# First mixer of a fused two-block kernel: one job behind the weighing, the value compression's weights in their own place, two copies moved on ScalarE

## The chip, the cores and the metric

The kernel runs on one core of a Trainium2 chip. The metric is the device time of one execution in microseconds (us). TensorE is PE, its weight load PEld, VectorE is DVE, ScalarE is ACT, GpSimd is POOL, SyncE is SP. Everything below happens between 42 and 165 us of an execution that takes a little over a millisecond; the rest of the program is untouched.

## What is computed

Two transformer blocks on 256 tokens of width 1024: two layers (each a mixer and a gated feed-forward net) and then a third with another mixer. The change sits in the first mixer, `mixer_ab`: eight heads of a sparse attention (compressed, selected and window branch) and eight heads of sliding-window attention with sinks, on one projection.

```python
def mixer_ab(h, w_in, w_out, cmp_wk, cmp_wv, cmp_pe, sinks, rel_table):
    proj = h @ w_in                      # queries, keys, values, gates
    o_a = nsa_attention(...)             # see below
    o_b = swa_sink_attention(...)        # softmax with a sink logit, window of 128
    return jnp.concatenate([o_a, o_b], axis=-1) @ w_out

# of nsa_attention: 15 windows of 32 positions, stride 16, per key/value group
kc = jnp.einsum('bnlgd,lde->bnge', k_cmp[:, gidx] + cmp_pe[:, None, :], cmp_wk)
vc = jnp.einsum('bnlgd,lde->bnge', v_cmp[:, gidx] + cmp_pe[:, None, :], cmp_wv)
p_cmp = masked_softmax(q·kc * scale + bias, dist >= 0)
o_cmp = p_cmp @ vc
# o = gates · (o_cmp, o_sel, o_win); with 256 tokens all blocks are selected
```

Beside it the modulation vectors `c @ mod_w` are built: each "job" multiplies 128 rows of a modulation matrix (1024 columns) by one column of `c` and adds it to an accumulator.

## The kernel before, in words

Every matrix product runs as three fp32r products of a high and a low part. The weights come in 512 KB units through a ring of six buffers (`raw`): SP loads a unit (`load_unit`, L650), ACT copies its high part (`split_high`, L810, into `wH`), DVE subtracts to get the low part (`split_low`, L1276, into `wL`), and PE multiplies (`three`, L1990 to L1992). Each buffer is free for the next load when its low part is made.

The mixer is an order written out by hand, the same 15 steps `s` on SP, ACT, DVE and PE. Each engine runs its own list in order; they meet at semaphores only. `AB_FILL[s]` says which projection or output unit PE multiplies in step `s`. In a step `s` (for 1 to 11) the engines do:

- PE: scores of two score tiles `2s`, `2s+1` (L2332, L2335); a unit (`ab_project` or, from step 9, `ab_out`); transposes of the probabilities of step `s-1` (`ab_turn`, L2347, which wait for `weighed_first` and `weighed`); values times probabilities of step `s-2` (`ab_pv`, L2364, L2367). From step 9 the first transpose stands ahead of the unit, the second behind it.
- DVE: weighing of step `s-1` (`ab_weigh`: L1639 or L1645 is its first instruction, L1651 its last); the low part of a finished feature tile (L1657); negated biased scores of the two tiles (`ab_neg`, L1629 and L1631); low parts of the next weight unit; the jobs (`do_job`, L627 or L629) up to `ab_jobs(s)`, which are two in most steps and one in steps 3, 6 and 10.
- ACT: copies of transposed probabilities (`ab_take_pt`, L1025); its half of the weighing (L1018); high part of a feature tile (L1034); high part of the next unit (L810); exponentials (`ab_exp`, L1005); copy of the projection (L884).
- SP: a load of a unit and loads of jobs. Job buffers are two (`modbuf[:, 0]` and `[:, 1]`), so the load of job n+2 is issued once job n is done.

The compressed branch is laid between: `compress` (L2266) in step 0 for keys (128 matmuls, L2277) and in step 1 for values (128 matmuls, L2280), `vrep` (L2448) in step 2, its scores (L2427) in step 3, its softmax on DVE in steps 3 and 4. In step 5 PE transposes the compressed probabilities (L2455), ACT copies them (`pcT`, L1084), and `ab_turn(2s-1)` of that step waits for that copy, since both use bank 3.

The weights of `compress` lie in `cw`, a view of `otok`, 1 MB in all, first for keys (L703), then for values (L714). So the load for the values waits until the key compression has read `cw`.

Of the kernel before, what the change touches and what calls it, by code (L numbers as in the profile page):

```python
# [168 lines left out]
def build_program(nc, A):  # L169
    with ExitStack() as ctx:  # L170
        def sb(name, shape, dt=F32):
            return ctx.enter_context(nc.sbuf_tensor(name, shape, dt))
# [12 lines left out]
        acc0 = sb("acc0", [P, MW])  # L185
        proj = sb("proj", [P, 13, S])
        acc1 = proj[:, :, :].rearrange("p a b -> p (a b)")[:, 0:MW]
        vt = sb("vt", [P, QT, 5, P])
        strips = sb("strips", [P, 8, S, 2])
        wst = strips[:, 0:2, :, :].rearrange("p a s j -> p (a s j)").rearrange("p (h c) -> p h c", h=H)  # L190
# [445 lines left out]
        def _(sp):  # L636
# [67 lines left out]
            for p in range(8, 12):  # L704
                load_unit(p)
            jobs_upto(JOBS_END["start"] + 2)
            for p in range(12, 14):
                load_unit(p)
            for s in range(AB_STEPS):
                if s == 1:  # L710

                    sp.wait_ge(misc_psum, misc["cmpk"] + 1)
                    for g in range(G):
                        sp.dma_start(cw[g * HD:(g + 1) * HD], A["cmp_w"][1]).then_inc(cw_landed, 16)  # L714
                if s == 6:
                    sp.dma_start(con[:, CONST_FIRST:], A["consts"][:, CONST_FIRST:]).then_inc(con_landed, 16)
                for e in AB_FILL[s]:
                    load_unit(e + RING)
                jobs_upto(ab_jobs(s))
# [68 lines left out]
        def _(act):  # L788
# [274 lines left out]
            for s in range(AB_STEPS):  # L1063
                if 2 <= s <= 9:
                    ab_take_pt(2 * s - 4)
                if 2 <= s <= 13:
                    ab_take_pt(2 * s - 3)
                if 1 <= s <= 12:
                    ab_weigh(s - 1)
                for f in range(8):  # L1070
                    if AB_FT_STEP[f] == s - 1:
                        ab_features_high(f)
                if 9 <= s <= 12:
                    ab_take_pt(2 * s - 2)
                split_upto(ab_split(s))
                if s < 12:
                    ab_exp(2 * s)
                    ab_exp(2 * s + 1)
                if s == 3:
                    act.wait_ge(cmp_sub, 1)  # L1080
                    nc.scalar.activation(cp, cs, ACT.Exp, scale=-1.0).then_inc(cmp_exp, 1)
                if s == 5:
                    act.wait_ge(pcT_psum, 1)
                    nc.scalar.activation(pcT, bank[3][:, 0:S].rearrange("p (q n) -> p q n", q=QT),  # L1084
                                         ACT.Copy).then_inc(pcT_ready, 1)
                for e in AB_FILL[s]:
                    if e < 16:
                        ab_take(e)
# [169 lines left out]
        def _(dve):  # L1258
# [417 lines left out]
            for s in range(AB_STEPS):  # L1676
                if 1 <= s <= 12:
                    ab_weigh(s - 1)
                for f in range(8):
                    if AB_FT_STEP[f] == s - 1:  # L1680
                        ab_features_low(f)
                if s < 12:
                    ab_neg(2 * s)
                    ab_neg(2 * s + 1)
                if s == 1:
                    take("cmpk")
                    dve.wait_ge(kc_zero, 1)
                    link(V.tensor_copy(kc[0:HD, 0, 0:NCMP], bank[7][0:HD, 0:NCMP]))
                    taken(V.tensor_copy(kc[HD:P, 1, 0:NCMP], bank[6][HD:P, 0:NCMP]))
                if s == 2:  # L1690
                    take("cmpv")
                    link(V.tensor_copy(vcs[0:NCMP, 0:HD], bank[7][0:NCMP, 0:HD]))
                    taken(V.tensor_copy(vcs[0:NCMP, HD:P], bank[6][0:NCMP, 0:HD]))
                split_upto(ab_split(s))
                if s == 2:
                    take("vrep")
                    rep = bank[7][:, 0:P].rearrange("p (g d) -> p g d", g=G)
                    for t in range(4):
                        hm = bcast(const("headmask").rearrange("p (g t) -> p t g", g=G)[:, t].unsqueeze(2), [P, G, HD])
                        ins = V.tensor_tensor(vcb(t).rearrange("p (g d) -> p g d", g=G), rep, hm, ALU.mult)  # L1700
                    taken(ins)
                if s == 3:
                    take("cscore")
                    for q in range(QT):
                        dst = cs[:, q * P:(q + 1) * P].rearrange("p (g t n) -> p g t n", g=G, n=16)
                        src = bank[7][:, q * P:(q + 1) * P].rearrange("p (t g n) -> p g t n", g=G, n=16)
                        bias = bc[:, q].rearrange("p n (g t) -> p g t n", g=G)
                        ins = V.tensor_tensor(dst, src, bias, ALU.add)
                        taken(ins) if q == QT - 1 else link(ins)
                    dve.wait_ge(misc_taken, misc["cscore"] + 1)  # L1710
                    s3 = cs.rearrange("p (r n) -> p r n", n=16)
                    link(V.tensor_reduce(cm[:, 0, :], s3, AX, ALU.min))
                    V.tensor_tensor(s3, s3, bcast(cm[:, 0, :].unsqueeze(2), [P, 16, 16]),
                                    ALU.subtract).then_inc(cmp_sub, 1)
                if s == 4:
                    dve.wait_ge(cmp_exp, 1)
                    p3 = cp.rearrange("p (r n) -> p r n", n=16)
                    link(V.tensor_reduce(cm[:, 1, :], p3, AX, ALU.add))
                    link(V.reciprocal(cm[:, 2, :], cm[:, 1, :]))
                    link(V.tensor_tensor(rg[:, :, :], cm[:, 2, :].rearrange("p (q h) -> p h q", q=QT),  # L1720
                                         bcast(const("rowvalid").unsqueeze(1), [P, H, QT]), ALU.mult))
                    link(V.tensor_tensor(rg[:, :, :], rg[:, :, :],
                                         gt[:, :, :].rearrange("p q (h j) -> p j h q", j=3)[:, 0], ALU.mult))
                    for q in range(QT):
                        pq = cp[:, q * P:(q + 1) * P].rearrange("p (h n) -> p h n", n=16)
                        last = V.tensor_tensor(pq, pq, bcast(rg[:, :, q:q + 1], [P, H, 16]), ALU.mult)
                    last.then_inc(cmp_weighed, 1)
                jobs_upto(ab_jobs(s))
            split_upto(29)
            mod_take("modA1")  # L1730
            norm_b(0, 0, 1, "modG0", BASE["f0"])
# [249 lines left out]
        def _(pe):  # L1981
# [283 lines left out]

            def compress(name, n):  # L2266

                pe.wait_ge(cw_landed, 32 * (n + 1))
                pe.wait_ge(kpe_ready, n + 1)
                misc_free(name)  # L2270
                win = pt[:, n, :].rearrange("p (l n) -> p l n", n=16)
                for l in range(CLEN):
                    for g in range(G):
                        r = slice(g * HD, (g + 1) * HD)
                        w, x_ = cw[r, l, :], win[r, l, 0:NCMP]
                        if n == 0:
                            last = mm(bank[7 - g][r, 0:NCMP], w, x_, start=(l == 0), stop=(l == CLEN - 1),  # L2277
                                      skip_group_check=True)
# [550 lines left out]
```

## Time and profile before

| | us |
|---|---|
| median of three timed runs | 1046.67 |
| lowest and highest | 1045.31, 1047.26 |
| profiled execution, its own time | 1044.85 |
| span of its trace | 1043.1 |
| PE busy in the span | 994.2 (95%) |
| DVE busy | 793.6 (76%) |
| ACT busy | 560.4 (54%) |

The trace covers 1043.1 of the profiled execution's 1044.85 us. Times within it are counted from the span's start. Matmuls overlap, so a busy PE is not a PE at its peak; idle time in brackets in a timeline says how long the engine had stood still before an instruction, and which instruction it had waited for.

### The profile page before, as it was taken

How to read it: one execution, taken by the hardware profiler on the slowest of the kernel's cores; microseconds unless marked ns; L12 is line 12 of the kernel's file. 1: busy time of each engine (PE TensorE's matmuls, PEld its weight loads, DVE VectorE, ACT ScalarE, POOL GpSimd, SP SyncE). 2: the span in 40 equal slices, each digit the busy share in tenths (PEclk: the TensorE clock that was granted, in tenths of full speed). 3: DMA queues.
4: the chain of work that ended last, by engine and by line, in shares of the span. 5: the costliest groups of instructions: out<-in, count | busy, mean ns of one | idle time of the engine just before them, and what ended most of it. 6: DMA issues, size and time to landing. Idle time of an engine off the chain costs nothing. (4 is left out here: it accounts for less than half of the span.)

```text
span 1043.1 us, 21347 instructions
## 1 busy us (share of the span) xinstructions
PE 994.2 (95%) x8118; PEld 959.4 (92%) x8118; DVE 793.6 (76%) x1320; ACT 560.4 (54%) x1126; POOL 4.6 (0%) x14
## 2 busy tenths in 40 slices
PE   6999989999999999999999999999998999999995
PEld 5997768899999999989899999998988989999995
DVE  4757875798888777888778888877766758777775
ACT  2444764544444456564454444446656456776664
POOL 0100000000000000000000000000000000000000
PEclk9998998999999999999999999999998999999999
DMA  9967767288888665832648888775612325455531
GB/s 356 344 206 226 248 220 265 88 328 309 301 301 304 248 252 174 300 118 74 230 181 304 304 301 302 284 263 177 246 66 74 126 98 182 181 186 187 188 144 42
DMA packets 62409, 227.59 MB, mean 218 GB/s; under 512 B 7010, under 2 KB 7266, under 8 KB 61956
## 3 DMA queue, kind: packets, MB, share of 16 engines
q1 hardware_dynamic: 61556, 224.02, 59.7%
q0 software_dynamic: 640, 2.10, 0.8%
q8 instruction: 47, 0.77, 0.3%
q10 hardware_dynamic: 144, 0.52, 0.1%
q14 instruction: 22, 0.18, 0.1%
HBM read 225.04 MB, written 1.57 MB: 217 GB/s over the span
## 5 line engine op out<-in xcount | busy, mean ns | idle before, releaser
L1990 PE MATMUL bank<-hH,wH 128*128 128x258 f32 (+1 forms) x1544 | 444.5, 288 | 11.1 <-DVE hL L1341 8.1
L1991 PE MATMUL bank<-hL,wH 128*128 128x258 f32 (+1 forms) x1544 | 438.2, 284 | 0.0
L1992 PE MATMUL bank<-hH,wL 128*128 128x258 f32 (+1 forms) x1544 | 436.6, 283 | 0.0
L1276 DVE TENSOR_TENSOR wL<-raw,wH 128x1024 fp32r<-128x1024 f32 x270 | 328.1, 1221 | 44.7 <-ACT wH L810 43.5
L1990 PEld LDWEIGHTS bank<-hH,wH 128*128 128x128 f32 x1544 | 292.7, 190 | 19.2 <-issue 10.6
L810 ACT ACTIVATE wH<-raw 128x1024 fp32r<-128x1024 f32 x270 | 276.6, 1047 | 43.5 <-PE bank L1992 25.1
L1992 PEld LDWEIGHTS bank<-hH,wL 128*128 128x128 f32 x1544 | 293.9, 190 | 0.0
L1991 PEld LDWEIGHTS bank<-hL,wH 128*128 128x128 f32 x1544 | 293.4, 190 | 0.4
L1990 PE MATMUL bank<-aH,wH 128*128 128x256 f32 x592 | 170.6, 288 | 3.0 <-DVE wL L1276 3.0
L1991 PE MATMUL bank<-aL,wH 128*128 128x256 f32 x592 | 169.7, 287 | 0.0
L1992 PE MATMUL bank<-aH,wL 128*128 128x256 f32 x592 | 169.6, 287 | 0.0
L1990 PEld LDWEIGHTS bank<-aH,wH 128*128 128x128 f32 x592 | 115.9, 196 | 4.2 <-DVE wL L1276 3.2
L1991 PEld LDWEIGHTS bank<-aL,wH 128*128 128x128 f32 x592 | 115.9, 196 | 0.0
L1992 PEld LDWEIGHTS bank<-aH,wL 128*128 128x128 f32 x592 | 115.7, 195 | 0.0
L930 ACT ACTIVATE fcol<-bank 128x1 f32<-128x1 f32 x132 | 15.2, 166 | 136.5 <-PE bank L1992 136.4
L1508 DVE TENSOR_TENSOR sn<-bank,rstd 128x256 f32<-128x256 f32 x44 | 18.7, 425 | 51.7 <-ACT fcol L930 51.7
L962 ACT ACTIVATE aH<-sn 128x256 fp32r<-128x256 f32 x66 | 27.5, 417 | 48.9 <-PE bank L1992 25.0
L629 DVE SCALAR_TENSOR_TENSOR acc<-modbuf,par,acc 128x1024 f32<-128x1024 f32 x28 | 35.9, 1281 | 10.0 <-DMA modbuf<-in_mod_w 9.2
L1528 DVE SCALAR_TENSOR_TENSOR pr<-sq,par,pr 128x255 f32<-128x255 f32 x44 | 19.4, 481 | 29.9 <-ACT pr L948 29.9
L935 ACT ACTIVATE sn<-sn,fcol 128x256 f32<-128x256 f32 x44 | 22.4, 510 | 28.2 <-DVE sn L1508 28.2
L856 ACT ACTIVATE hH<-x,sc 128x256 fp32r<-128x256 f32 x40 | 18.6, 502 | 23.8 <-DVE x L1385 17.2
L944 ACT ACTIVATE sq<-sq,fcol 128x256 f32<-128x256 f32 x44 | 20.1, 503 | 21.0 <-DVE sq L1519 21.0
(351 smaller groups left out, 1144.0 us busy)
## 6 DMA issues: line engine op xcount, KB each, us to landing
raw<-in_weights SPq DMA_DIRECT2D x270, 512.0 KB, 4.6
modbuf<-in_mod_w SPq DMA_DIRECT2D x69, 512.0 KB, 6.1
modbuf<-in_w_ada SPq DMA_DIRECT2D x36, 512.0 KB, 6.2
strips<-in_mod_w SPq DMA_DIRECT2D x16, 512.0 KB, 7.1
strips<-in_w_ada SPq DMA_DIRECT2D x12, 512.0 KB, 6.9
strips<-bias_table POOLq DMA_DIRECT2D x8, 256.0 KB, 7.2
otok<-in_cmp_w SPq DMA_DIRECT2D x4, 512.0 KB, 8.7
raw<-in_mod_w SPq DMA_DIRECT2D x2, 512.0 KB, 5.0
```

What stands on the lines that cost most here:

```text
L629: ops.scalar_tensor_tensor(out=dst, in0=src, scalar=cc[:, k:k + 1], in1=dst, op0=ALU.mult, op1=ALU.add).then_inc(mod_used, 1)
L810: nc.scalar.activation(wH[:, slot, :], raw[:, slot, :], ACT.Copy).then_inc(hi_ready[c], 1)
L856: nc.scalar.activation(hH[:, k, 0:S], x[:, k, :], ACT.Copy, scale=sc1[:, a, k:k + 1]).then_inc(hH_ready, 1)
L935: nc.scalar.activation(sn[:, t % 2, 0:S], sn[:, t % 2, 0:S], ACT.Silu, bias=fcol[:, t % 2, 0:1]).then_inc(silu_ready, 1)
L944: last = nc.scalar.activation(z, z, ACT.Identity, bias=fcol[:, t % 2, n:n + 1])
L962: nc.scalar.activation(aH[:, t % 2, :], sn[:, t % 2, S:2 * S], ACT.Copy).then_inc(aH_ready, 1)
L1276: V.tensor_tensor(wL[:, slot, :], raw[:, slot, :], wH[:, slot, :].bitcast(F32), ALU.subtract).then_inc(lo_ready[c], 1)
L1508: V.tensor_tensor(sn[:, t % 2, 0:S], gate_bank[:, 0:S], rstd[:, :], ALU.mult).then_inc(g_scaled, 1)
L1528: chain.inc(V.scalar_tensor_tensor(out=dst[:, 1:S], in0=z[:, 0:S - 1], scalar=row[:, 4 * n:4 * n + 1], in1=dst[:, 1:S], op0=ALU.mult, op1= ...
L1990: mm(out, lhs_h, rhs_h, start=start, stop=False, skip_group_check=True)
L1991: mm(out, lhs_h, rhs_l, start=False, stop=False, skip_group_check=True)
L1992: return mm(out, lhs_l, rhs_h, start=False, stop=stop, skip_group_check=True)
```

## The change

Four edits, all in the first mixer.

1. The value compression's weights get a place of their own: half in tiles 9 to 12 of `proj` (where `hot_cmp` lies until the `bc` matmuls L2402 have read it), half in the last third of `acc0` (first written by the seventeenth job of the mixer, in step 9). SP loads them in four pieces of 256 KB behind the first two job loads and ahead of units 12 and 13, after a wait for the `bc` matmuls; the wait for the key compression and the two loads in step 1 are gone.
2. On DVE one job of a step stands behind the weighing of that step instead of ahead of it, in steps that have two. Steps with one job keep it at their end.
3. On ACT, in step 5, the copy `pcT` stands ahead of the high part and the exponentials instead of behind them, with its wait for PE's transposes.
4. On ACT, in steps 9 to 12, the high part of the next unit stands ahead of `ab_take_pt(2 * s - 2)` instead of behind it.

```diff
@@ allocation
+        cw_values = [t.rearrange("p (l e) -> p l e", e=HD)
+                     for t in (proj[:, 9:13, :].rearrange("p a s -> p (a s)"), acc0[:, 2 * D:3 * D])]
@@ SP
             jobs_upto(JOBS_END["start"] + 2)
+            sp.wait_ge(misc_psum, misc["bc"] + 1)
+            for n in range(2):
+                for g in range(G):
+                    sp.dma_start(cw_values[n][g * HD:(g + 1) * HD],
+                                 A["cmp_w"][1][:, n * CLEN // 2:(n + 1) * CLEN // 2]).then_inc(cw_landed, 16)
             for p in range(12, 14):
                 load_unit(p)
             for s in range(AB_STEPS):
-                if s == 1:
-
-                    sp.wait_ge(misc_psum, misc["cmpk"] + 1)
-                    for g in range(G):
-                        sp.dma_start(cw[g * HD:(g + 1) * HD], A["cmp_w"][1]).then_inc(cw_landed, 16)
@@ ACT
                 if 1 <= s <= 12:
                     ab_weigh(s - 1)
+                if s == 5:
+                    act.wait_ge(pcT_psum, 1)
+                    nc.scalar.activation(pcT, bank[3][:, 0:S].rearrange("p (q n) -> p q n", q=QT),
+                                         ACT.Copy).then_inc(pcT_ready, 1)
                 for f in range(8):
                     if AB_FT_STEP[f] == s - 1:
                         ab_features_high(f)
+                split_upto(ab_split(s))
                 if 9 <= s <= 12:
                     ab_take_pt(2 * s - 2)
-                split_upto(ab_split(s))
                 if s < 12:
                     ab_exp(2 * s)
                     ab_exp(2 * s + 1)
...
-                if s == 5:
-                    act.wait_ge(pcT_psum, 1)
-                    nc.scalar.activation(pcT, bank[3][:, 0:S].rearrange("p (q n) -> p q n", q=QT),
-                                         ACT.Copy).then_inc(pcT_ready, 1)
@@ DVE
                 if 1 <= s <= 12:
                     ab_weigh(s - 1)
+                    jobs_upto(ab_jobs(s - 1))
...
-                jobs_upto(ab_jobs(s))
+                jobs_upto(min(ab_jobs(s), ab_jobs(s - 1) + 1) if 1 <= s <= 11 else ab_jobs(s))
@@ PE, compress
-                pe.wait_ge(cw_landed, 32 * (n + 1))
+                pe.wait_ge(cw_landed, 32 if n == 0 else 96)
...
-                        w, x_ = cw[r, l, :], win[r, l, 0:NCMP]
+                        w = cw[r, l, :] if n == 0 else cw_values[2 * l // CLEN][r, l % (CLEN // 2), :]
+                        x_ = win[r, l, 0:NCMP]
```

## Rows read from the trace of the kernel before

**Rows 1.** The page, part 2: granted TensorE clock in 40 slices of 26.1 us.
```profile
PEclk9998998999999999999999999999998999999999
```

**Rows 2.** Windows: length; busy PE, PEld, DVE, ACT, POOL; granted clock, DMA share, GB/s.
```profile
100.00:134.00 34.00, 31.54 (x252) 25.40 (x248) 30.90 (x88) 26.30 (x85) 0.00 (x0) 0.96 0.70 242
134.00:180.00 46.00, 39.97 (x295) 35.23 (x292) 32.14 (x68) 25.08 (x64) 0.00 (x0) 0.89 0.67 235
```

**Rows 3.** Waits of PE, 76 to 162: total, times, longest.
```profile
PE bank L2347 <- ACT pr L1018: 2.7, 3, 1.8
```

**Rows 4.** Timeline of PE: start, length, line, operation, idle time before it.
```profile
84.25 3.75 PE L2280 MATMUL bank<-otok,pt 64*15 64x64 f32 x128 [0.93 <-DMA otok<-in_cmp_w]
...
93.23 0.48 PE L2448 MATMUL bank<-vcs,con 15*128 15x128 f32 x2 [0.51 <-DVE vcs L1693]
...
98.46 0.88 PE L2347 MATMUL bank<-con,pr 128*128 128x128 f32 x6 [0.39 <-ACT pr L1018]
...
113.98 0.55 PE L2347 MATMUL bank<-con,pr 128*128 128x128 f32 x3 [2.46 <-ACT pt L1084]
...
136.05 0.55 PE L2347 MATMUL bank<-con,pr 128*128 128x128 f32 x3 [1.82 <-ACT pr L1018]
...
149.89 0.54 PE L2347 MATMUL bank<-con,pr 128*128 128x128 f32 x3 [0.47 <-ACT pr L1018]
...
157.99 0.90 PE L2347 MATMUL bank<-con,sq 128*128 128x128 f32 x3 [2.73 <-ACT sq L1018]
```

**Rows 5.** Timeline of SP, its DMA issues: start, length, line.
```profile
54.38 7.07 SPq L650 DMA_DIRECT2D raw<-in_weights  x3
76.92 1.11 SPq L714 DMA_DIRECT2D otok<-in_cmp_w  x2
```

**Rows 6.** The `bc` matmuls: count, ns min/median/max, first and last start.
```profile
L2402 PE MATMUL bank<-par,proj x16: 190/276/276, 48.6 to 50.2; 128*128 128x32 f32 x16
```

**Rows 7.** Windows of 2 us, columns as in rows 2.
```profile
70.00:72.00 2.00, 2.00 (x19) 2.00 (x18) 2.00 (x8) 1.70 (x8) 0.00 (x0) 1.00 0.00 0
112.00:114.00 2.00, 0.02 (x1) 0.02 (x1) 2.00 (x2) 2.00 (x10) 0.00 (x0) 1.00 0.84 291
138.00:140.00 2.00, 2.00 (x11) 2.00 (x11) 0.87 (x1) 2.00 (x7) 0.00 (x0) 0.50 0.91 348
162.00:164.00 2.00, 2.00 (x12) 2.00 (x11) 1.82 (x2) 1.09 (x2) 0.00 (x0) 0.50 0.68 268
```

**Rows 8.** Timeline of ACT, columns as in rows 4.
```profile
70.31 0.40 ACT L1005 ACTIVATE pr<-sn,nm 128x128 f32<-128x128 f32 x1 [0.86 <-DVE nm L1631]
...
110.26 0.70 ACT L1018 ACTIVATE pr<-pr,sm 128x128 f32<-128x128 f32 x2 [2.24 <-DVE sm L1641]
...
113.56 0.36 ACT L1084 ACTIVATE pt<-bank 128x256 f32<-128x256 f32 x1
...
151.93 0.49 ACT L1025 ACTIVATE pt<-bank 128x384 f32<-128x384 f32 x1 [1.54 <-PE bank L2367]
...
157.53 0.69 ACT L1018 ACTIVATE sq<-sq,sm 128x128 f32<-128x128 f32 x2 [1.67 <-DVE sm L1646]
```

**Rows 9.** Timeline of DVE, columns as in rows 4.
```profile
87.96 2.67 DVE L629 SCALAR_TENSOR_TENSOR acc<-modbuf,par,acc 128x1024 f32<-128x1024 f32 x2 [6.72 <-DMA modbuf<-in_mod_w]
...
94.24 0.47 DVE L1700 TENSOR_TENSOR sn<-bank,con 128x128 f32<-128x128 f32 x2
...
115.42 1.28 DVE L629 SCALAR_TENSOR_TENSOR acc<-modbuf,par,acc 128x1024 f32<-128x1024 f32 x1 [1.06 <-DMA modbuf<-in_mod_w]
...
118.03 0.42 DVE L1657 TENSOR_TENSOR aL<-bank,aH 128x256 fp32r<-128x256 f32 x1 [0.38 <-ACT aH L1034]
...
153.40 1.22 DVE L1276 TENSOR_TENSOR wL<-raw,wH 128x1024 fp32r<-128x1024 f32 x1 [1.20 <-ACT wH L810]
...
157.13 0.16 DVE L1645 TENSOR_TENSOR sm<-sm,sinkx 128x4 f32<-128x4 f32 x1
```

**Rows 10.** Job loads (L660) issued from 84 to 160.
```profile
DMA to landing us min/median/max: 3.3/3.9/6.3
```

## The prediction, written before the changed kernel ran

> **What bounds the kernel now.** I read the page first. PE is busy for 95% of the span, and its clock is at full speed but for a few slices, among them the fourth and the seventh, in which the first mixer lies [rows 1]. So a saving has to be PE's idle time or PE's slow time in that mixer. Then the windows of the stage [rows 2]. From 100 to 134 us DVE is busy 30.90 of 34 us, PE 31.54: two lists of nearly the same length, and where PE stands still it may be DVE that is late. From 134 to 180 PE is busy 39.97 of 46, at a granted clock of 0.89. The chip grants two levels, 2.4 and 1.2 GHz, so 0.89 is 0.22 x 46 = 10 us at the lower one, which cost 5 us. Third, PE's waits by releaser: the transposes L2347 wait for ACT's half of the weighing three times, 2.7 us in all, 1.8 the longest [rows 3]. Last the timelines, for the places. PE's idle times that the edits touch are 0.93 (value compression waits for its weights), 0.51 (`vrep` waits for `vcs`), 0.39 (transposes of step 3), 2.46 (step 5, waits for the copy `pcT`), 1.82 (step 9), 0.47 (step 11) and 2.73 (step 12) [rows 4]. Together they are 9.31 us, the most that idle time can give.
>
> **Edit 1, the weights.** Removed: a wait of SP for the key compression and two loads, issued at 76.92 [rows 5]. They land behind 83.3, where PE is ready for them, hence the 0.93. Added: a wait of SP for the `bc` matmuls, which start for the last time at 50.2 [rows 6], and four issues. Two issues took 1.11 us [rows 5], so I take 2.2 for four. Queued behind them on SP are units 12 and 13, and the first of these went out at 54.38, because it waited for a ring buffer. 50.5 + 2.2 = 52.7 lies ahead of that, so the issues cost nothing. If this cover were gone, unit 12 would start up to 2.2 us later. The megabyte itself now stands ahead of units 12 to 14 in a busy queue. From 70 to 72 the DMA engines moved nothing [rows 7], so the queue has room. At the 242 to 348 GB/s of later windows [rows 2, 7] 1 MB is 3 to 4.3 us, by which unit 12 is late. ACT takes unit 12 just ahead of the exponentials of step 0, where it now waits 0.86 us for DVE [rows 8]. At most some 3 us of delay reach these exponentials, and PE transposes them only behind the value compression, which ended at 84.25 + 3.75 = 88.0. Cost nothing, bounds 0 and 0.5. The value compression starts 0.93 earlier.
>
> The larger effect is behind SP's removed wait. The loads of the next two jobs stood behind it, and DVE stood still for 6.72 us, to 87.96, then did two jobs and only then weighed step 1 [rows 9]. Now these loads go out when the first two jobs are done, in step 0, ahead of the 76.92 of the old issue. Job loads took 3.3 to 6.3 us to land in the later stretch [rows 10]. DVE asks at 87.96 - 6.72 = 81.2; at the very worst they land at 76.9 + 6.3 = 83.2, so DVE's wait is 0 to 2 us, and I take 0. DVE is done with both jobs and the weighing (under 4 us) when PE's next scores come. Then `vcs` is no longer late and the 0.51 goes. PE reaches `vrep` 0.93 + 0.51 = 1.44 earlier, at 91.8. DVE multiplies its result when the matmuls end, at 91.8 + 0.48 = 92.3, against 94.24 [rows 9]: DVE leads by 1.9 us from there.
>
> **Edit 2, the job behind the weighing.** A job is 1.28 us, two in a row 2.67 [rows 9]. The weighing that PE waits for comes 1.28 us earlier against DVE's own list, and nothing else on DVE moves against that list, since the job still stands ahead of feature parts and scores. Step 3: PE's wait of 0.39 needs DVE and ACT 0.39 + 1.44 = 1.83 earlier, and they are 1.9 + 1.28 earlier. It goes, PE leads by 1.83. Behind the weighing the job also covers the 0.38 us for which DVE waits for ACT's feature part [rows 9], in the two steps (6 and 8) that have both. The later job load now has a later user: the wait of 1.06 at 115.42 [rows 9] mostly goes. Bounds 0 to 1.06, I take 1.06, because the two loads no longer go out back to back, and their users lie further apart too.
>
> **Edit 3, `pcT`.** PE's 2.46 ended with a copy of 0.36 us that began at 113.56 behind a weight copy and four exponentials [rows 8]. Ahead of them, it runs while PE does the three transposes that lie between, whose like took 0.55 [rows 4], so the 2.46 goes: bounds 1.9 and 2.46, I take 2.46. PE leads by 4.29. The price is a new wait in ACT's list. Behind it are unit 16's high part and the exponentials of step 5. ACT's weighing of step 4 began at 110.26 and took 0.7 [rows 8]; with DVE's lead of 1.9 + 1.28 ACT is done with it at 107.8. PE's two transposes were over near 113.98 - 2.46 - 0.5 = 111.0, now at 109.2. So ACT loses 1.4, and DVE, which needs the high part behind it, about 0.6 (between 0 and 1.4). The exponentials ended at 113.56 and now end about 1.2 earlier, while PE comes 4.3 earlier; but PE asks for their transposes only behind the scores and the whole unit of step 6. That unit is the cover; without it up to 1.4 would be lost.
>
> **Step 9, where DVE decides.** DVE's lead there is 1.9 - 0.6 + 1.06 + 2 x 0.38 = 3.1, and 1.28 for the job that it does behind the weighing: 4.4. PE's lead is 4.29, and it had 1.82 to wait. So the transposes at 136.05 come 4.4 earlier, and 1.7 of the 1.82 stays. What is late next is again the weighing.
>
> **Edit 4, the high part ahead of a copy.** DVE waited 1.20 us for ACT's high part at 153.40, and ACT had stood idle 1.54 before the copy that it put first [rows 8, 9]. The high part goes into that idle time. Its inputs are old: unit 22 has had its buffers free since step 9. The copy is delayed by nothing that PE asks for before its next unit ends. Step 11: between 0 and 0.47, I take 0.3. Step 12: the weighing at 157.13 comes 1.20 + 1.28 earlier, but ACT is free for its half only 1.67 earlier than 157.53 [rows 8]. The 2.73 shrinks by 1.67.
>
> Idle time saved: 4.4 + 0.3 + 1.67 = 6.4 us.
>
> **The clock.** PE was granted 0.50 in 138 to 140, behind the idle 1.82, and in 162 to 164, behind the idle 2.73; but full speed in 112 to 114, in which it did nothing [rows 4, 7]. So idle time is followed by a fall in some places, not in all. Step 9 keeps its wait, and I leave its fall. In step 12 the wait shrinks to 1.1, and of the 5 us that slow matmuls cost between 134 and 180 I take 1.7 as saved: bounds 0 and 5. The Trainium skill, "TensorE: Matmul & The Clock Gate", section "Why this matters for your kernels", advises to avoid mid-kernel drops by keeping idle gaps under a limit, which lies above every gap of this stretch. By that rule the shorter waits would not change the clock at all; the trace speaks against it, since falls follow the 1.82 and the 2.73.
>
> 6.4 + 1.7 = 8.1. I take off 0.4 for new small waits at margins that I put under 1 us (in steps 7 to 9 PE, 4.3 ahead, follows closely behind DVE, 3 ahead). Forecast: 7.7 us less. The profiled execution would go from 1044.85 (span 1043.1 and 1.75 around it) to 1037.2. The median of the timed runs lies 1.8 above the profiled one, so 1046.67 - 7.7 = 1039.0.
>
> **Rivals.** *The clock gives nothing and a lead is returned.* The falls stay in number and length, so 6.4 - 0.4 = 6.0 is left: 1040.7. If the job loads do not come earlier, the 1.06 is missing in step 9 too: 1041.7. For it: the falls do not go by idle time alone [rows 7]. *The falls go.* All 5 us of 134 to 180 come back, and the one of 100 to 134 (0.96 granted, 2.7 us at the lower level, 1.4 lost [rows 2]): 6.0 + 6.4 = 12.4, 1034.3. Against it: step 9 keeps a wait of 1.7. *DVE is the bound throughout.* With 30.90 busy of 34, if `vrep` and the new wait of ACT take DVE's lead away, PE's gains of steps 1 to 5 are returned at step 9 and only the job's 1.28 is left: 1045.4, no measurable change. It needs DVE's lead of 1.9 to vanish; it decides when DVE's new idle time exceeds 1.8 us there. *Slower.* The value compression, transposes and scores now follow each other without the idle 0.93 and 0.51, but also without a weight unit between; if such a run of small matmuls is followed by the lower clock, as PE's granted clock was below full in the fourth slice of the span, which begins right behind the key compression [rows 1], each us at 1.2 GHz costs 0.5. It decides when more than 12 us come on top of what is slow now; to be slower by 0.2% it takes 17, and then the time is 1048.8. Nothing in the rows comes near that.
>
> **How the numbers follow.** Forecast (1037.5 to 1040.5): 0.42. No clock, or a lead returned (1040.5 to 1043.5): 0.27. More falls gone (1033.5 to 1037.5): 0.18. DVE bound, no change: 0.08. Slower: 0.05. A measurement of this kernel can tell 0.2%, 2.1 us, from no change. So faster 0.87, same 0.08, slower 0.05. The range 1034.5 to 1043.5 leaves out the last two cases (0.13) and the end of the third.
>
> **What would show it.** Right: no DMA wait at L2280, no 6.72 on DVE; no wait at the transposes behind L1084's copy; a wait of 1.5 to 1.9 left at step 9 and near 1.1 at step 12; ACT idle before L1084. Wrong: a wait for scores (L2335) on DVE's side that grows, exponentials late in step 6, a job load that DVE waits for in most steps, or a lower granted clock in 84 to 100 or 137 to 141.

## The result, and the profile after

| | before | after |
|---|---|---|
| median, us | 1046.51 (4 runs) | 1030.97 (4 runs) |
| lowest and highest | 1045.31, 1047.26 | 1029.80, 1035.35 |
| profiled execution, its own time | 1044.85 | 1030.14 |
| span of its trace | 1043.1 | 1028.3 |
| mean granted clock of that span | 0.985 | 0.994 |
| PE / DVE / ACT busy | 994.2 / 793.6 / 560.4 | 985.0 / 792.2 / 559.5 |

The ratio is 0.986, 95% interval 0.9829 to 0.9891. A second batch of four runs of the same changed kernel gave 1034.08 (0.9881, 0.9853 to 0.991). So the change takes 12.6 to 15.5 us (each batch against the runs of before beside it), where 7.7 was forecast; the first median lies 8 us below the forecast and 3.5 below the range, the second 0.4 below the range.

In the changed kernel line numbers are higher by 2 on ACT and DVE and by 4 on PE: L2351 are the transposes (L2347 before), L2368 is values times probabilities (L2364), L2281 and L2284 are the key and the value compression, L2459 the transposes for `pcT`, L1074 its copy, L812 and L1278 high and low part, L631 the job.

The clock of the page, in 40 slices of 25.7 us, after:

```profile
PEclk9999999999999999999999999999999999999998
```

The two slices below nine tenths in the first mixer [rows 1] are gone. PE's waits from 76 to 158 us, after (what it waits for; total, times, longest):

```profile
PE bank L2351 <- ACT pr L1020: 2.0, 1, 2.0
PE bank L2368 <- DVE hL L1659: 1.2, 2, 0.6
PE bank L2351 <- ACT sq L1020: 0.9, 1, 0.9
PE bank L2368 <- DVE aL L1659: 0.2, 1, 0.2
```

These are 4.3 us. The same view of before, from 76 to 162, sums to 10.3 (with the 2.7 for `pr` of [rows 3]). Idle time saved: 6.0 us. What is left is a wait of 2.0 in step 9 and one of 0.9 in step 12 (1.82 and 2.73 before [rows 4]), and two short ones for DVE's low part of the features.

PE in the timeline, after (start, length, operation; idle time before it in brackets, here none):

```profile
80.30 1.96 PE L2284 MATMUL bank<-proj,pt 64*15 64x64 f32 x64
82.09 1.95 PE L2284 MATMUL bank<-acc,pt 64*15 64x64 f32 x64
...
104.15 0.38 PE L2459 MATMUL bank<-con,rstd 128*128 128x128 f32 x2
```

The value compression starts at 80.30 instead of 84.25 [rows 4], with no wait for a load. That is 3.95 earlier, of which only 0.93 is idle time. The rest shows in the windows (length; busy PE, PEld, DVE, ACT, POOL; granted clock, DMA share, GB/s). Before:

```profile
76.00:100.00 24.00, 22.18 (x268) 19.00 (x268) 14.31 (x47) 9.14 (x30) 0.00 (x0) 0.86 0.69 213
100.00:133.00 33.00, 30.54 (x242) 24.74 (x240) 30.00 (x87) 25.36 (x82) 0.00 (x0) 0.96 0.71 246
133.00:181.00 48.00, 41.97 (x310) 36.66 (x306) 33.73 (x70) 26.62 (x68) 0.00 (x0) 0.89 0.67 236
```

After, with about the same work in the three windows together (812 matmul records against 820):

```profile
76.00:100.00 24.00, 24.00 (x310) 20.72 (x309) 20.80 (x70) 15.16 (x48) 0.00 (x0) 1.00 0.59 197
100.00:124.50 24.50, 24.29 (x198) 19.55 (x194) 23.22 (x69) 19.26 (x61) 0.00 (x0) 1.00 0.74 254
124.50:168.00 43.50, 39.14 (x304) 34.64 (x304) 34.81 (x71) 27.87 (x75) 0.00 (x0) 0.96 0.78 275
129.00:133.00 4.00, 4.00 (x22) 4.00 (x22) 3.93 (x15) 2.69 (x11) 0.00 (x0) 0.57 0.89 311
```

A granted clock of 0.86 over 24 us is 0.14 x 24 = 3.4 us lost. By the same reckoning before lost 3.4 + 1.3 + 5.3 = 10.0 us in these stretches, and after 0 + 0 + 1.7. In this pair of executions the clock gave back more than the idle time. Below, a "fall" is a stretch in which the granted clock is 0.50, the lower level. Short windows show where the falls are. Before: 75.6 to 82.5 (from the end of the key compression on, which runs from 72.5 to 76.9), 99.5 to 102.9 (step 3), 137.1 to 140.5 (behind the wait of step 9), 157.6 to 164.4 (around that of step 12), 6.8 us at 803 and 4.9 us at the end. After: 129.2 to 132.7, behind the wait of 2.0, and 8.2 us in all from 1013 on.

One profiled execution says little of the clock, since the falls vary. But every timed run lists its span and its mean granted clock. I split each: "full" is span x clock, "lost" is span x (1 - clock), the most that the low level can have cost. It also counts low clock while PE has little to do: from 1036 to 1042 the clock of before is 0.68, but PE is busy for 0.21 us. The clock has three digits, so one run is good to 0.5 us, a mean to less. Over the four chips used, the means of before differ by 0.5 in full and 0.8 in lost, so rows can be compared across chips to about 1 us. Means:

| kernel | runs | median | ratio to before, interval | full | lost |
|---|---|---|---|---|---|
| before, four chips | 79 | 1046.9 | | 1030.0 | 15.1 |
| after, both batches | 8 | 1030.97, 1034.08 | 0.986, 0.9881 | 1022.4 | 8.5 |
| edit 1 alone | 10 | 1043.12 | 0.9964, .9943 to .9986 | 1028.3 | 13.3 |
| edit 2 alone | 12 | 1043.62 | 0.997, .9952 to .9988 | 1028.4 | 13.5 |
| edit 4 alone | 10 | 1046.92 | 0.9997, .9978 to 1.0016 | 1027.5 | 17.1 |
| without edit 1 | 4 | 1037.2 | 0.9929, .9907 to .9952 | 1025.3 | 10.4 |
| without edit 2 | 10 | 1042.73 | 0.9961, .9948 to .9973 | 1025.5 | 15.6 |
| without edit 3 | 4 | 1034.96 | 0.9883, .9854 to .9911 | 1024.3 | 9.3 |
| without edit 4 | 4 | 1034.91 | 0.989, .9856 to .9925 | 1025.2 | 8.5 |
| before, waits filled | 12 | 1043.68 | 0.9977, .9962 to .9992 | 1033.3 | 8.7 |
| without edit 2, waits filled | 6 | 1039.08 | 0.9932, .9913 to .995 | 1027.4 | 9.3 |
| after, waits filled | 4 | 1032.33 | 0.9855, .9831 to .9879 | 1023.0 | 7.5 |

So by the means the change takes 7.6 us at full clock, and 6.6 us of clock. The 6.0 us of idle time saved are of the one profiled pair, in which full differs by 5.3 (1027.5 and 1022.1, good to 0.5 each); why the means differ by more is open.

### The profile page after: what moved, and what is told of

Same layout as the page of the kernel before. It is cut to its first block and busy times, and to the rows that moved or that the text cites. A ratio compares the mean times of both kernels' runs of the same rounds, so it can differ in the third digit from the quotient of the medians.

```text
span 1028.3 us, 21349 instructions
## 1 busy us (share of the span) xinstructions
PE 985.0 (96%) x8118; PEld 951.8 (93%) x8118; DVE 792.2 (77%) x1320; ACT 559.5 (54%) x1126; POOL 4.6 (0%) x14
## 5 line engine op out<-in xcount | busy, mean ns | idle before, releaser
L1993 PE MATMUL bank<-hH,wH 128*128 128x258 f32 (+1 forms) x1544 | 443.4, 287 | 11.4 <-DVE hL L1343 8.4
L1278 DVE TENSOR_TENSOR wL<-raw,wH 128x1024 fp32r<-128x1024 f32 x270 | 327.9, 1220 | 41.1 <-ACT wH L812 39.9
L812 ACT ACTIVATE wH<-raw 128x1024 fp32r<-128x1024 f32 x270 | 276.6, 1048 | 45.5 <-DMA raw<-in_weights 22.8
L631 DVE SCALAR_TENSOR_TENSOR acc<-modbuf,par,acc 128x1024 f32<-128x1024 f32 x28 | 35.8, 1280 | 2.2 <-DMA modbuf<-in_mod_w 2.1
```

What stands on the lines that cost most here:

```text
L631: ops.scalar_tensor_tensor(out=dst, in0=src, scalar=cc[:, k:k + 1], in1=dst, op0=ALU.mult, op1=ALU.add).then_inc(mod_used, 1)
L812: nc.scalar.activation(wH[:, slot, :], raw[:, slot, :], ACT.Copy).then_inc(hi_ready[c], 1)
L1278: V.tensor_tensor(wL[:, slot, :], raw[:, slot, :], wH[:, slot, :].bitcast(F32), ALU.subtract).then_inc(lo_ready[c], 1)
L1993: mm(out, lhs_h, rhs_h, start=start, stop=False, skip_group_check=True)
```

## The experiments

Two theories stood against each other. The clock theory: the clock falls where PE stands still in steps 5, 9 and 12, so the change earns its clock gain by taking waits away there. Its rival: the clock has other causes (the order of work, chance, the run of small matmuls), and the waits have only their own length to give. A wait can't be taken away without its cause, but it can be filled: dummy matmuls of 128 x 128 by 128 on constants, into an unused bank, ahead of PE's wait. The wait for the other engine stays in the code, and PE stands still for less of it.

**Before, filled in steps 9 and 12 (bfill).**

```diff
 # ab_turn, before
+                if b >= 16:
+                    keep_clock(bank[6], {16: 12, 22: 14}.get(b, 0))
                 pe.wait_ge(weighed_first, b + 1)
                 pe.wait_ge(weighed, b + 1)
```

The two waits for the weighing now also stand behind the waits for ACT's copies (lines not shown), in every kernel filled at steps 9 and 12.

> The kernel before, with dummy matmuls (128 columns, into an unused part of PE's own bank 6) put where PE stands idle: 12 ahead of the transposes of step 9 (idle 1.82 us) and 14 ahead of the first transposes of step 12 (idle 2.73). The output is unchanged and so is every wait; the dummies fill about 1.4 and 1.7 us of idle time. Theory A, PE's clock follows how much PE does: the falls to 1.2 GHz behind these two places (3.4 and 6.8 us long in the profile of before) go or become rarer, 2 to 5 us less, about 1042.5. Theory B, gaps of this size do not matter to the clock and the falls have another cause: no change, 1046.5.

Measured: 1046.56, ratio 0.9994 (0.9978 to 1.0009). Lost fell from 15.1 to 10.9, full rose from 1030.0 to 1033.6. In its trace there is no fall from 120 to 181, where before has two; there is one at 115.7 to 119.1, behind the wait of step 5 (2.7 us), which this kernel leaves unfilled. Inconclusive in time, since full rose by about what lost fell. By 0.24 us each (below) 12 and 14 of them are longer than the waits of 1.82 and 2.73. So later fills are shorter.

**After, filled (afill).** The same edit with 14 and 6 dummies.

> The changed kernel, with 14 dummy matmuls ahead of the transposes of step 9 (idle 2.0 us there) and 6 ahead of those of step 12 (idle 0.9). Theory A: the fall that is left behind step 9 (3.4 us at 1.2 GHz) goes in most executions, 1 to 2 us less than the changed kernel, about 1029.5, and its slow executions of 1035 become rare. Theory B: no change, 1031.

Measured: 1038.0 (0.9905, 0.987 to 0.994), slower than after, against both theories: full 1024.7, 2.3 more, lost 9.7. The timeline shows a part of why (start, length, line):

```profile
128.97 3.39 PE L2157 MATMUL bank<-con 128*128 128x128 f32 x28
```

Fourteen dummies (28 records) took 3.39 us, 0.24 each, where the wait to be filled was 2.0. The fill ran 1.4 over. There was no fall from 84 to 200 in that trace, which lost 12.4 us all the same, at 76 to 83.5, 783 to 804 and the end, places that the fill doesn't touch. Two of the five runs took 1032.6, three 1038.0 to 1040.7; what sets the three apart beyond the 2.3 is not settled.

**Edit 1 alone, and all but edit 1.** Edit 1 as in the diff of the change; `no1` is after with these lines taken back (the loads shortened, the parts on PE and the allocation left out):

```diff
-            sp.wait_ge(misc_psum, misc["bc"] + 1)
-            for n in range(2):
-                for g in range(G):
-                    sp.dma_start(cw_values[n][g * HD:(g + 1) * HD], ...)
...
+                if s == 1:
+                    sp.wait_ge(misc_psum, misc["cmpk"] + 1)
+                    for g in range(G):
+                        sp.dma_start(cw[g * HD:(g + 1) * HD], A["cmp_w"][1]).then_inc(cw_landed, 16)
```

> Edit 1 alone (value compression weights in their own place, loaded early). Idle time by the prediction's steps: 0.93 + 0.51 + 0.39 in steps 1 to 3, and DVE's lead of 1.9 + 1.06 at step 9 lets PE keep 3.0. By idle time alone 1043.5. If the two falls behind the key compression and behind step 3 (6.8 and 3.4 us long in the profile of before) go with it too, 5 us more: 1038.5. DMA wait at the value compression gone in both cases.

> Edits 2, 3 and 4 without edit 1. Idle time by the prediction's steps: 0.39 in step 3, 2.46 in step 5 of which DVE's lead at step 9 (1.28 for the job, 1.06, 2 x 0.38, less 0.6) leaves 2.5, then 0.3 and 1.67: 4.5 in all, 1042. With the clock of steps 9 to 12 also at full speed as in the changed kernel: 5 more, 1037. If edit 1 is what removed the falls, it stays at 1042.

Measured: alone 1043.12, full 1.7 less than before; taken from after, 1037.2, full 2.9 more and lost 10.4. So without edit 1 most of the clock gain stays, as the 1037 of the expectation has it. PE's waits of edit 1 alone, 76 to 162:

```profile
PE bank L2350 <- ACT pr L1020: 3.3, 3, 1.8
PE bank L2350 <- ACT sq L1020: 2.7, 1, 2.7
PE bank L2350 <- ACT pt L1086: 2.7, 1, 2.7
```

The waits for the weights, for `vcs` and of step 3 (0.93 + 0.51 + 0.39) are gone, and those of steps 9 and 12 are what they were. Ahead of step 5's wait for `pcT`, which grew from 2.46 to 2.7, PE now waits 1.07 for the weighing, at 108.80: most of the lead is used up there. Alone edit 1 is worth about its own waits, and more with edits 2 to 4, which let the lead through.

**After once more, and filled within the key compression (akfill).** A fall that starts at 74.5 to 76.5, near the end of the key compression, is in 12 of the 16 traces of this study, with or without the change. In before PE had not stood still since 68.56. One dummy on every second pass of one of its two loops, 15 in all:

```diff
+                            if g == 1 and l % 2 == 2 - 1 and l < CLEN - 1:
+                                keep_clock(bank[6], 1)
```

These dummies lie in a bank in which compressed keys are being accumulated, so the compressed keys come out otherwise; the work is the same in kind and number.

> The changed kernel once more, for more executions of it beside others on one chip. Each execution lists its span and its mean granted clock; span times clock is what the execution would take at full clock, span times (1 - clock) is what slow matmuls can have cost at most. The four executions so far: 1022.8 and 7.2 us; 20 executions of the kernel before: 1029.7 and 15.7. Theory A (the change took falls of the clock away): again 1023 and 6 to 9, median 1030 to 1033. Rival (the first four executions were lucky in where falls came): the second figure goes back to 11 to 13, median near 1037.

> The changed kernel with 15 dummy matmuls of 128 columns laid between the 128 matmuls of 15 columns of the key compression, one behind every fourth. The output is unchanged. They cost about 15 x 0.12 = 1.8 us of PE, on its path. Theory A, a run of matmuls with few columns lets the clock fall: the fall that five of six profiles show right behind the key compression (6.8 us long, 3.4 lost) goes; net 0 to 1.6 us faster than the changed kernel. Theory B, columns do not matter to it: 1.8 slower, and the falls stay.

Measured: after again 1034.08. With the fill 1045.99 (0.999, 0.9974 to 1.0006): full 6.6 us more than after, lost 15.0. At the 0.24 us of a dummy measured above, the 15 are an estimated 3.6 us of work and not the 1.8 expected. The window from the start of the fall on:

```profile
75.50:96.00 20.50, 20.50 (x148) 16.94 (x147) 6.58 (x22) 4.06 (x14) 0.00 (x0) 0.50 0.23 81
```

PE is busy for all of these 20.5 us and is granted 0.50 for all of them. Here the clock theory fails: this fall is not one of standing still. It stands at the long run of small matmuls (64 x 64 by 15), and with more PE work laid between them it was three times as long as in before. That the small matmuls cause it isn't shown: no run is without them.

**All but edit 4, all but edit 3.** After with the two lines of edit 4 swapped back, and after with `pcT` back behind the exponentials:

```diff
 # no4, ACT
-                split_upto(ab_split(s))
                 if 9 <= s <= 12:
                     ab_take_pt(2 * s - 2)
+                split_upto(ab_split(s))
```

> The changed kernel without edit 4 (the high part goes behind the copy again in steps 9 to 12). By the prediction's steps: the 0.3 of step 11 and 0.2 to 0.4 of step 12 come back as idle time, 0.5 to 0.7 us at full clock. If the longer wait of step 12 brings its fall back, 1 to 3 us more. So 1031.5 by idle time alone, 1033 to 1035 with the fall.

> The changed kernel without edit 3 (the copy pcT behind the high part and the exponentials again). PE waits 2.46 us in step 5 again, but DVE, not held for 0.6 by ACT's wait, sets step 9: PE would keep 3.65 of lead there instead of 4.4, so 0.7 us at full clock. The idle time of step 9 goes (0 instead of 2.0), so by theory A the fall behind step 9 goes and one behind step 5 may come. 1031.7 by idle time; up to 2 us either way by the clock.

Measured: without edit 4 1034.91, full 2.8 more than after; without edit 3 1034.96, full 1.9 more. For edit 4 0.5 to 0.7 was expected, for edit 3 0.7. Neither changes lost by more than the spread. PE's waits without edit 4, 76 to 160:

```profile
PE bank L2351 <- ACT pr L1020: 2.5, 2, 2.0
PE bank L2368 <- DVE hL L1659: 1.9, 2, 1.3
PE bank L2351 <- ACT sq L1020: 1.3, 1, 1.3
PE bank L2368 <- DVE aL L1659: 1.2, 1, 1.2
PE bank L2336 <- DVE nm L1633: 0.5, 1, 0.5
```

7.4 us, 3.1 more than after. Of these 1.7 are at L2368, where PE waits for the low part of the features (3.1 instead of 1.4), and the trace of before has only 1.0 in all there. The waits of steps 11 and 12 grow by 0.9 (0.48 and 0.46), near what was expected; the rest appears at other places, once PE is early. Without edit 3 the wait for `pcT` is back, grown from 2.46 to 3.4, and in the same place the clock falls, from 108.3 to 111.7:

```profile
108.25 0.85 PE L2351 MATMUL bank<-con,pr 128*128 128x128 f32 x3 [3.41 <-ACT pt L1086]
```

```profile
107.00:112.00 5.00, 3.75 (x17) 2.06 (x19) 4.02 (x7) 2.79 (x11) 0.00 (x0) 0.66 0.95 369
112.00:168.00 56.00, 52.44 (x432) 45.13 (x429) 45.88 (x108) 37.95 (x108) 0.00 (x0) 1.00 0.75 262
```

But in that kernel steps 9 and 12 then wait only 0.4 and 0.9: PE's lead was spent at step 5, and there is no fall behind. That is why edit 3, 2.46 us of idle time on paper, is worth 1.9 in the end and nothing in clock.

**The right number of dummies (bfill2, afill2).** Before with 9, 6 and 7 in steps 5, 9 and 12; after with 7 and 2 in steps 9 and 12.

```diff
 # PE, bfill2 (in the mixer's steps; ab_turn as in bfill, with {16: 6, 22: 7})
                     if s == 5:
+                        pe.wait_ge(proj_done, AB_NUMBER[11] + 1)
+                        keep_clock(bank[4], 9)
                         pe.wait_ge(pcT_ready, 1)
```

> The kernel before with fewer dummies, so that they fit into the idle time (0.24 us each in a row, as the first filled kernel showed): 9 into the 2.46 of step 5, 6 into the 1.82 of step 9, 7 into the 2.73 of step 12. Waits and output unchanged. Theory A (falls of the clock follow PE's idle places): span times clock stays at 1030, span times (1 - clock) goes from 15.4 to 10 to 12, median 1042 to 1044. If theory A carries the whole of the change's clock gain, it ends near the 8.5 of the changed kernel. Theory B (the falls have nothing to do with these waits): 1046.7.

> The changed kernel with 7 dummies in the 2.0 us of step 9 and 2 in step 12. Theory A: span times clock stays at 1022.4, the other figure falls from 8.5 by 0.5 to 1.5 (one of two profiles had a fall of 3.4 us behind step 9), median 1031 to 1032.5, faster than the changed kernel by 1 to 2. Theory B: as the changed kernel, 1033.

Measured: before filled 1043.68 (0.9977, 0.9962 to 0.9992), lost 8.7 instead of 15.1, full 3.3 more. Windows of before filled:

```profile
111.00:115.00 4.00, 3.58 (x31) 2.58 (x31) 3.49 (x5) 2.78 (x11) 0.00 (x0) 1.00 1.00 367
132.00:142.00 10.00, 8.74 (x72) 7.04 (x71) 8.11 (x21) 6.35 (x21) 0.00 (x0) 1.00 0.65 202
142.00:180.00 38.00, 34.17 (x276) 31.00 (x275) 25.47 (x50) 20.96 (x49) 0.00 (x0) 1.00 0.74 266
```

The clock is full where before had 0.89 [rows 2], though every wait for another engine is still in the code. So the clock theory holds for steps 9 and 12: useless matmuls in the waits bring lost down by 6.4 us, as much as the whole change does. But only 3.2 us of them reach the time (1046.9 to 1043.7), since full, which was expected to stay, rose by 3.3. PE's waits from 76 to 168 still sum to 7.7 us, beside some 5.3 us of dummies (22 at 0.24, an estimate), where before has 10.3: no longer slowed, PE waits more for lists that come no earlier, as 1.64 us for the weights of the value compression (0.93 in before) and 0.97 at 141.76 (none). That the change keeps its clock gain because it makes those lists earlier too is argued, not tested. And not all of the 6.4 need be of these steps. In the two profiled executions 5.1 of 7.7 us are, and the rest lies at falls elsewhere, which vary by chance. After filled is at 1032.33: lost 7.5, 1 less than after, full 0.6 more. That can't be told from after (1030.97 and 1034.08). Nothing is left there to fill.

**All but edit 2, and edit 4 alone.**

```diff
 # no2, DVE (after, taken back)
                     ab_weigh(s - 1)
-                    jobs_upto(ab_jobs(s - 1))
...
-                jobs_upto(min(ab_jobs(s), ab_jobs(s - 1) + 1) if 1 <= s <= 11 else ab_jobs(s))
+                jobs_upto(ab_jobs(s))
```

> The changed kernel without edit 2 (both jobs ahead of the weighing again). By the prediction's steps the weighing of step 9 comes 1.28 later, where PE waits for it anyway, and that of step 12 by 0.5 more than ACT's own bound: 1.8 us at full clock, and longer waits there, so falls behind steps 9 and 12 more often, 1 to 2 us. 1035 to 1037. If the wait of step 9 grows by more than 1.28, DVE's list held PE at more places than the prediction counted.

> Edit 4 alone. By the prediction's steps 0.3 us in step 11 and 1.2 us in step 12 (the weighing comes 1.20 earlier on DVE). 1045 by idle time. Leaving this edit out of the changed kernel cost 2.8 us at full clock where the prediction had 0.6, so the rival is that it is worth up to 3 here too, and with rarer falls behind step 12 up to 2 more: 1042.

Measured: without edit 2 1042.73, of which full is 4.5 below before, and lost is 15.6, that of before. The 1035 to 1037 expected was missed by the clock, 7.1 us of it instead of 1 to 2. This is the largest single difference of the study: 8.7 to 11.8 us between it and after, with one job per step moved. The timeline and the windows without edit 2:

```profile
134.40 0.90 PE L2350 MATMUL bank<-con,pr 128*128 128x128 f32 x3 [3.43 <-ACT pr L1020]
...
155.50 0.55 PE L2350 MATMUL bank<-con,sq 128*128 128x128 f32 x3 [1.44 <-ACT sq L1020]
```

```profile
132.00:141.00 9.00, 6.60 (x35) 5.56 (x36) 7.44 (x21) 4.76 (x16) 0.00 (x0) 0.62 0.79 250
156.00:162.00 6.00, 5.43 (x35) 4.94 (x35) 5.27 (x5) 2.35 (x4) 0.00 (x0) 0.72 0.86 284
```

PE comes earlier by edits 1, 3 and 4, DVE does not, and PE's lead ends as a wait of 3.4 us in step 9, with 6.8 us at the lower clock, from 133.1 to 139.9, that begin within it. Edit 4 alone: 1046.92, full 2.5 less than before and lost 2.0 more; no change that can be measured, where 1045, or 1042 by the rival, was expected.

**No edit 2, but its waits filled (no2fill), and edit 2 alone (only2).** Whether edit 2 brings the clock by shortening the waits, or by something else that it does, was open. `no2fill` is `no2` with dummies at the places of `bfill`, 12 and 5.

> Edits 1, 3 and 4 as in the run without edit 2, which took 1042.7 us and lost 15.6 us to the clock at most, with 12 dummy matmuls ahead of step 9's wait (3.4 us there) and 5 ahead of step 12's (1.4 us). At 0.24 us each they lie inside the waits; the waits themselves stay. Theory (PE's idle places in steps 9 and 12 bring the falls that edit 2 avoids): no fall in 130 to 165, the loss is 8 to 10 us, and the time 1036 to 1039. Rival (edit 2's share of the clock comes from something else, the order of work or the DMA queue): the loss stays at 14 to 16, 1042 to 1044.

> The kernel before with edit 2 alone: one job behind the weighing. Theory (the clock is given back where PE no longer waits in steps 9 and 12, wherever the cause lies): the waits of DMA, vcs and pcT stay, the waits for the weighing shrink by 1.3 each at most, full-speed time about 1.5 to 3 us below that of the kernel before, the loss 9 to 13, time 1039 to 1043. Rival (edit 2 is worth its gain only together with edit 1, which gives DVE its lead): the full-speed time falls by under 1.5, the loss stays at 14 to 16, time 1045 to 1047.

Measured, `no2fill`: 1039.08 (0.9932, 0.9913 to 0.995), lost 9.3 instead of 15.6, full 1.9 more for the dummies. Its timeline and windows:

```profile
127.38 2.94 PE L2156 MATMUL bank<-con 128*128 128x128 f32 x24
131.27 0.52 PE L2352 MATMUL bank<-con,pr 128*128 128x128 f32 x3 [0.94 <-ACT pr L1020]
...
138.20 0.52 PE L2352 MATMUL bank<-con,sq 128*128 128x128 f32 x3 [0.93 <-ACT sq L1020]
```

```profile
126.00:136.00 10.00, 8.53 (x71) 7.58 (x72) 8.02 (x19) 7.24 (x27) 0.00 (x0) 1.00 0.76 241
136.00:160.00 24.00, 21.08 (x174) 17.89 (x173) 20.31 (x43) 15.84 (x43) 0.00 (x0) 1.00 0.74 254
```

With the job still ahead of the weighing, filling alone brings the loss from 15.6 to 9.3. So edit 2 earns its clock by the waits it takes away in steps 9 and 12, not by the order of work as such. Edit 2 alone gave 1043.62, 0.997 (0.9952 to 0.9988), lost 13.5: between what the two theories gave. Its trace has short waits for the weighing in steps 9 and 12 (0.5 and 1.3) and no fall there, but the wait for `pcT` has grown to 3.4 and that for the value compression's weights to 3.3, and there is a fall at each: from 111.9 to 118.7 and from 84.6 to 88.0.

## Why the prediction was wrong, point by point

**The idle time: right in the profiled pair.** 6.4 less 0.4 was forecast. At the places of [rows 4] 9.31 became 2.9, so 6.4 was saved; at L2368 waits grew by 0.4; 6.0 in all. By the means over runs, full fell by 7.6, 1.6 more than that. In its parts: no DMA wait at the value compression, no wait for `vcs`, none in step 3, none for `pcT`, as forecast. At `pcT` ACT's new wait is 0.20 us, not a loss of 1.4:

```profile
103.68 0.70 ACT L1020 ACTIVATE pr<-pr,sm 128x128 f32<-128x128 f32 x2 [1.57 <-DVE sm L1643]
104.57 0.38 ACT L1074 ACTIVATE pt<-bank 128x256 f32<-128x256 f32 x1 [0.20 <-PE bank L2459]
```

PE's transposes for it were done at 104.5, 4.7 us ahead of the 109.2 that I had put, because PE was 6.7 us ahead there and not 1.83 (the clock, below); and DVE, the later one here, had the weighing ready only at 103.6. Step 9 keeps 2.0 where 1.7 was forecast, step 12 0.9 where 1.1 was.

**DVE's job loads: right.** DVE stood still for 6.72 us before its jobs [rows 9]. After, the job begins at 80.41 with no wait, and between it and the next stands the weighing:

```profile
80.41 1.28 DVE L631 SCALAR_TENSOR_TENSOR acc<-modbuf,par,acc 128x1024 f32<-128x1024 f32 x1
81.61 0.17 DVE L1641 RECIPROCAL sm<-sm 128x4 f32<-128x4 f32 x1
82.66 1.28 DVE L631 SCALAR_TENSOR_TENSOR acc<-modbuf,par,acc 128x1024 f32<-128x1024 f32 x1
```

The megabyte ahead of the units did make a unit late, by more than the 3 to 4.3 us taken: ACT waited 4.49 us for one at 73.07 of its timeline. It cost PE nothing, since the key compression began at 72.55 against 72.47.

**DVE's lead: wrong in size, right in place.** DVE was put 4.4 us ahead at step 9; PE's transposes there came 8.5 earlier (127.52 against 136.05). DVE too is earlier by more than the sum of its idle times, because it follows PE's scores: when PE is no longer slow, they come earlier. One such wait stands in the trace of before: 4.07 us for scores, which ended at 78.50, within the fall. The sum counted only waits for loads and for ACT. That this is what made DVE's lead larger is argued, not tested.

**Edit 4: mis-sized.** 0.3 in step 11 and a part of step 12's 1.67 were forecast; taken out of the full change it costs 2.8 us at full clock, 3.1 in PE's waits. More than half of that (1.7) stands at L2368, where PE waits for features. The step went by waits that the trace of before shows (1.0 in all at that line). It didn't ask which waits PE's own lead would uncover. The idle sum came out right even so, since with edit 4 in place these waits don't appear.

**The clock: the step that failed.** "I take 1.7 as saved: bounds 0 and 5." Measured over all runs: 15.1 - 8.5 = 6.6, above the upper bound. Of the 6.5 us between the forecast (6.0 + 1.7) and the means (7.6 + 6.6) this term has 4.9. What failed is its rule: a third of the loss for a wait that shrinks by 60%, and nothing for step 3. In the trace of before the fall at step 12 cost 3.4 of the 5 us. It is gone in both traces of after, where the wait is 0.87, and so is the one of step 3 (1.7). The term also left out 76 to 100, where before lost 3.4 us. Whether that matters isn't known: the first trace of after has no fall there, its second has one at 76.5 to 80.

The runs show the falls as a matter of chance with odds that go with how long PE stands still. Where the waits of steps 9 and 12 were filled, none of five traces has a fall between 125 and 165; where they weren't, eight of eleven have. Wait by wait, in steps 9 and 12 of these eleven: a fall at none of the seven waits under 1 us, at three of the four of 1.3 to 1.5, and at nine of the eleven of 1.8 to 3.4. Elsewhere it is alike: in step 5 none at 2.46 and 2.48 but one each at 2.70, 2.71, 3.41 and 3.41; at the value compression none from 0.87 to 1.64, and one each at 1.92 and 3.31. These counts were made afterwards, and the fall of step 3, behind 0.39, doesn't fit them. After itself has a fall in its first profiled execution (behind the 2.0) and none at that place in its second, with the same wait. So a mean over runs is to be forecast, not the falls of one execution, and the loss per run, some 15 us, was to be had from the clocks that every run lists.

The rival "the falls go" (12.4 us, 1034.3) had the mechanism and nearly the size; it was given 0.18. What spoke against it, that step 9 keeps 1.7, was true, and the fall there did stay in one of two traces. That the first median, 1030.97, came even lower than 1034.3 is in part luck: the second was 1034.08. The Trainium skill, "TensorE: Matmul & The Clock Gate", section "Why this matters for your kernels", advises to keep idle gaps between bursts of matmuls below a limit, which lies above the waits of steps 5, 9 and 12 in before. The traces here disagree: falls stand at waits of 1.82, 2.0 and 2.73 us, and filling those of 1.8 to 2.7 us in before took the loss from 15.1 to 8.7. I was right to set the rows above the rule, but took the middle.

**What stays open.** Some 8.5 us are still lost in after. Part of it lies at the key compression, in some executions only, and part in the last quarter of the program, at 780 to 810 and from 1013 on, where the kernels don't differ. Why the fall at the key compression is absent, 3.4 or 6.8 us long with the same code ahead of it is not settled. Whether its share differs between before and after can't be told either: lost differs by as much between before and before with steps 5, 9 and 12 filled (15.1 to 8.7). And the median of after differed by 3 us between two batches of four, so a difference below that, as between after and after filled, is not decided.

## What to carry to other kernels

Read the loss to the clock per run (span x (1 - granted clock), mean over all runs) before costing anything, and count a PE wait at 1 to 3 us in a busy stretch with the slow matmuls that may follow it: here 6.0 us of idle time taken away brought 6.6 us of clock along. The clock alone pays less: with the waits filled, 6.4 us less lost was 3.2 us less time. When PE is made earlier, the engine it waits for has to come earlier too; edits 1, 3 and 4 without edit 2 turned PE's lead into one wait of 3.4 us and kept the whole clock loss of before. For each edit ask what it is worth in the company of the others, since a wait that is absent before may be the first thing that a lead uncovers.

## What was not expected of the hardware

- PE fully busy with small matmuls was granted 1.2 GHz for 20.5 us on end (20.50 busy of 20.50, granted 0.50). Being busy by the profile is not enough to keep the clock.
- A dummy matmul of 128 x 128 by 128 in fp32 took 0.24 us in a row of 14 (3.39 us), and 2.94 us for 12. So a wait of 2 us takes some 7 or 8 of them; with 14 there, and 6 in step 12, the time at full clock was 2.3 us longer.
- Falls of the clock move from one execution to the next of one kernel: lost was 6.2 in one run of after and 11.4 in another.
